# First FFN layer: gate and up in Strassen's form of seven half-size products, h in four chunks, down chunk by chunk

## The edit

In the first FFN layer, gate and up are computed together. One unit is now one 128-column tile of gate and one of up. The tokens are cut in two halves (`HALF` = 256), the features in two halves (`KH` = 4 tiles each) and the columns in up and gate, and the 2 x 2 x 2 block product is done with seven block products in place of eight (the form of Strassen and Winograd). The sums of blocks of `u` (`s3`, `s_raw` with three sums) are made once for each tile while the GLU's result comes in, and those of the weights (`t_raw` with four sums) for each unit; each sum and each raw block is split in high and low parts. Partial results that several outputs share are made in one bank and copied by ScalarE into another, on which TensorE goes on adding (`seed`). The hidden tiles come in chunks of 6, 6, 6 and 4; after each chunk four down units of two output tiles each multiply it, VectorE scales the banks by `rs` and adds them to the residual. In the last chunk the next norm's tiles are made behind each down unit. Loops of the first FFN layer are unrolled on all engines; the second FFN layer is as before.

```diff
+CHUNKS = [(0, 6), (6, 6), (12, 6), (18, 4)]
+DOWN = 4
+HALF = SEQ // 2
+KH = KT // 2
+PART = KH * P
+def chunk_units():
+    out, q = [], 0
+    for c, (first, n) in enumerate(CHUNKS):
+        out += [("S", c, j, q + j // 2) for j in range(n)]
+        out += [("D", c, d, 0) for d in range(DOWN)]
+        q += n // 2
+    return out
+UNITS = chunk_units()
...
-GLU_SPLIT_AT = (0, 2, 4, 7)
+GLU_SPLIT_AT = (0, 2)
...
+            def chunked_units(layer):
+                for n, (kind, c, j, q) in enumerate(UNITS):
+                    s, pair = n % 2, PAIR0[f"ffn{layer}"] + n // 2
+                    first, tiles = CHUNKS[c]
+                    if kind == "S":
+                        cols = slice(P * (first + j), P * (first + j) + P)
+                        sp.wait_ge(w_lo_ready[s], pair)
+                        sp.dma_start(w_raw[:, s, 0:2 * PART].rearrange("p (k n) -> p k n", k=KT),
+                                     up_v[layer][:, :, cols]).then_inc(up_loaded[s], 16)
+                        sp.dma_start(w_raw[:, s, 2 * PART:4 * PART].rearrange("p (k n) -> p k n", k=KT),
+                                     gate_v[layer][:, :, cols]).then_inc(w_loaded[s], 16)
+                    else:
+                        load_unit(s, pair, down_v[layer][:, first:first + tiles, 256 * j:256 * j + 256], tiles, 256)
+            chunked_units(0)
+            sp.wait_ge(w_used[1], PAIR0["ffn0"] + len(UNITS) // 2 - 2)
...
+            def set_banks(layer, fed):
+                for b in (0, 1, 4):
+                    open_bank(b, FREE0[f"ffn{layer}"][b])
+                    pe.matmul(bank[b][:, :], fed[:, 0, 0:P], fed[:, 0, :], start=True, stop=True)
             for i in range(2):
                 for s in range(2):
+                    if i and s:
+                        set_banks(0, g_hi)
...
+                def terms(o, wh, wl, k, hi, lo, first, end):
+                    cols = slice(P * k, P * k + P)
+                    pe.matmul(o, wh[:, cols], hi, start=first, stop=False, skip_group_check=True)
+                    pe.matmul(o, wh[:, cols], lo, start=False, stop=False, skip_group_check=True)
+                    return pe.matmul(o, wl[:, cols], hi, start=False, stop=end, skip_group_check=True)
...
+                def p7(s):
+                    for k in range(KH):
+                        early(k, 2, True)
+                        mm = terms(z_bank(s)[:, 0:HALF], *summed(s, 0), k, s3_hi[:, k, :], s3_lo[:, k, :], False, k == KH - 1)
+                    mm.then_inc(z_ready[s], 1)
...
+                def hidden_unit(s, pair, c, q, fresh):
+                    free0 = FREE0[f"ffn{layer}"]
+                    seeds0 = 3 * (HT * layer + q)
+                    pe.wait_ge(w_lo_ready[s], pair + 1)
+                    open_bank(3 * s + 1, free0[3 * s + 1] + q)
+                    p1(s, fresh)
+                    open_bank(6 + s, wide_free(layer, c, q - sum(n for _, n in CHUNKS[:c]) // 2))
+                    if fresh:
+                        p5_part(s, range(KH - 1), True)
+                        pe.wait_ge(seeded[s], seeds0 + 1)
+                        p2(s, range(KH - 1), True)
+                        p6(s, range(KH - 1), True)
+                        p5_part(s, range(KH - 1, KH), True)
+                        p2(s, range(KH - 1, KH), True)
+                        p6(s, range(KH - 1, KH), True)
+                    else:
+                        p5_part(s, range(KH), False)
+                        pe.wait_ge(seeded[s], seeds0 + 1)
+                        p6(s, range(KH), False)
+                        p2(s, range(KH), False)
+                    pe.wait_ge(seeded[s], seeds0 + 2)
+                    p7(s)
+                    p3(s)
+                    pe.wait_ge(seeded[s], seeds0 + 3)
+                    p4(s)
+                def down_unit(s, pair, c, d):
+                    first, tiles = CHUNKS[c]
+                    fills = wide_free(layer, c, tiles // 2 + d)
+                    pe.wait_ge(w_lo_ready[s], pair + 1)
+                    steps = [(m, k) for m in range(2) for k in range(tiles)]
+                    if d == 0:
+                        steps = [(m, k) for m in range(2) for k in range(tiles - 1)] + [(m, tiles - 1) for m in range(2)]
+                    for m, k in steps:
+                        if k == 0:
+                            open_bank(6 + m, fills)
+                        pe.wait_ge(h_split, FT * layer + first + k + 1)
+                        at = 256 * k + P * m
+                        mm = product(bank[6 + m][:, :], s, slice(at, at + P), hid_hi[:, k, :], hid_lo[:, k, :], k == 0, k == tiles - 1)
+                        if k == tiles - 1 and m == 0:
+                            mm.then_inc(bank_full[6], 1)
+                    mm.then_inc(w_used[s], 1)
+                for n, (kind, c, j, q) in enumerate(UNITS):
+                    s, pair = n % 2, PAIR0[f"ffn{layer}"] + n // 2
+                    if kind == "S":
+                        hidden_unit(s, pair, c, q, n == 0)
+                    else:
+                        down_unit(s, pair, c, j)
+                    if n == 0:
+                        rms_sum(norm)
+            chunked_products(0, 0)
 
 
             def head(h, first):
                 pair = h * 3 + PAIR0["ret"]
                 fill = [h * 3 + FREE0["ret"][b] for b in range(8)]
-                two_tiles(0, pair, [0, 1], fill[0:2], u_split, 8)
+                two_tiles(0, pair, [0, 1], fill[0:2], u_split, 0)
                 if first:
                     rms_sum(1)
                     rms_columns(6, FREE0["norm1"][6])
...
+                def seed(n, nth):
+                    q, s = UNITS[n][3], n % 2
+                    act.wait_ge(z_ready[s], 3 * (HT * layer + q) + nth)
+                    if nth == 2:
+                        act.wait_ge(bank_free[3 * s + 1], free0[3 * s + 1] + q)
+                        into = bank[3 * s + 1][:, 0:HALF]
+                    else:
+                        act.wait_ge(bank_free[3 * s], free0[3 * s] + q)
+                        into = bank[3 * s][:, HALF * (nth // 3):HALF * (nth // 3) + HALF]
+                    copy(into, bank[3 * s + 2][:, 0:HALF]).then_inc(seeded[s], 1)
+                def p5_copy(n):
+                    q, s = UNITS[n][3], n % 2
+                    act.wait_ge(p5_ready[s], HT * layer + q + 1)
+                    act.wait_ge(bank_free[3 * s + 1], free0[3 * s + 1] + q)
+                    copy(p5[s], bank[6 + s][:, 0:HALF]).then_inc(bank_free[6 + s], 1)
...
+                for n, (kind, c, j, q) in enumerate(UNITS):
+                    s, pair = n % 2, PAIR0[f"ffn{layer}"] + n // 2
+                    if kind == "S":
+                        if is_s(n + 1):
+                            raw_high(layer, n + 1)
+                        else:
+                            down_high(layer, n + 1)
+                        seed(n, 1)
+                        if is_s(n - 2):
+                            hidden_high(n - 2)
+                        if is_s(n + 1):
+                            sum_high(layer, n + 1, 0)
+                        p5_copy(n)
+                        seed(n, 2)
+                        if is_s(n + 1):
+                            sum_high(layer, n + 1, 1)
+                        if is_s(n - 1):
+                            silu(n - 1)
+                        seed(n, 3)
+                        if n == 0:
+                            root(0)
+                        continue
+                    if j == 0:
+                        silu(n - 1)
+                        hidden_high(n - 2)
+                        hidden_high(n - 1)
+                    if j == 2 and is_s(n + 2):
+                        raw_high(layer, n + 2)
+                    if n + 1 == len(UNITS):
+                        split_weights(0, pair + 1)
+                    elif is_s(n + 1):
+                        sum_high(layer, n + 1, 0)
+                        sum_high(layer, n + 1, 1)
+                    else:
+                        down_high(layer, n + 1)
+                    if c == len(CHUNKS) - 1:
+                        for m in range(2):
+                            act.wait_ge(x_added, KT * (len(CHUNKS) * layer + c) + 2 * j + m + 1)
+                            u_high(1, 2 * j + m, next_gain)
+                            act.wait_ge(sum_done, KT + 1 + 2 * j + m + 1)
+                            square(2 * j + m)
+                split_weights(1, PAIR0["ret"])
...
+                if t == 5:
+                    raw_high(0, 0)
+                if t == 6:
+                    sum_high(0, 0, 0)
+                    sum_high(0, 0, 1)
                 act.wait_ge(x_new, t + 1)
-                u_high(0, t, V_FFN0)
+                if t < KH:
+                    early_high(0, t, V_FFN0)
+                else:
+                    late_high(0, t, V_FFN0)
                 square(t)
-            root(0)
+                if t < KH:
+                    early_sum_high(0, t)
```

(165 more changed lines are left out.)

178 lines of the change are left out of this document (167 added, 11 removed), and 3 rows, old and new, of the table fills.

## The program it belongs to

```python
D_MODEL, SEQ, DEPTH, FFN_HIDDEN = 1024, 512, 2, 2816

def rmsnorm(x, g):
    y = x * lax.rsqrt(jnp.mean(jnp.square(x), axis=-1, keepdims=True) + NORM_EPS)
    return y * g

def swiglu(u, w_gate, w_up, w_down):
    h = jax.nn.silu(u @ w_gate) * (u @ w_up)
    return h @ w_down

for i in range(DEPTH):
    x = x + (s5_mixer if i % 2 == 0 else retention_mixer)(rmsnorm(x, ...), ...)
    x = x + swiglu(rmsnorm(x, ffn_norm[i]), ffn_w_gate[i], ffn_w_up[i], ffn_w_down[i])
return rmsnorm(x, final_norm)
```

## The kernel as it stood

| | before |
|---|---|
| median of 3 runs | 1275.67 us |
| span of the profiled execution | 1274.6 us |
| PE (TensorE matmul) busy | 1240.5 us, 97% |
| PEld (weight load, overlaps PE) busy | 1031.8 us, 81% |
| DVE (VectorE) busy | 671.5 us, 53% |
| ACT (ScalarE) busy | 463.7 us, 36% |
| POOL (GpSimd) busy | 64.5 us, 5% |
| chain of waits that ended last | PE 93%, POOL 3%, DVE 1%, ACT 1% |
| granted TensorE clock | 9 of tenths (90% or more) in all 40 slices |

### Its profile

One profiled execution on the slowest core, in us unless ns is written; L12 is line 12 of the kernel. 1 busy time (PEld: TensorE's weight loads), 2 busy tenths in 40 slices (PEclk: granted clock), 3 DMA queues, 4 the chain that ended last, 5 costly groups with the idle time before them and its releaser, 6 DMA issues.

```text
span 1274.6 us, 16378 instructions
## 1 busy us (share of the span) xinstructions
PE 1240.5 (97%) x6469; PEld 1031.8 (81%) x6469; DVE 671.5 (53%) x771; ACT 463.7 (36%) x493; POOL 64.5 (5%) x84
## 2 busy tenths in 40 slices
PE   3899999999999999999999999999999999999997
PEld 3778888888888888888888888888888888888886
DVE  8997754443444444646655465643454444444443
ACT  6555443233333333333343333422333333332232
POOL 5940000000000000000000000000000000000000
PEclk9999999999999999999999999999999999999999
DMA  5663333333323334323232133233232323323331
GB/s 116 153 123 100 99 100 99 99 99 99 99 68 90 92 91 138 108 66 108 67 99 94 45 107 99 66 99 98 67 124 77 102 92 99 99 68 91 95 109 66
DMA packets 143376, 121.31 MB, mean 95 GB/s; under 512 B 5528, under 2 KB 135632, under 8 KB 143312
## 3 DMA queue, kind: packets, MB, share of 16 engines
q1 hardware_dynamic: 141680, 118.23, 30.3%
q10 hardware_dynamic: 1664, 2.62, 1.0%
HBM read 114.29 MB, written 2.10 MB: 91 GB/s over the span
## 4 chain that ended last, share of the span: by engine, by line
PE 93%; POOL 3%; DVE 1%; ACTq 1%; ACT 1%; DMA 0%; issue 0%; SPq 0%; DVEq 0%; POOLq 0%
PE bank L738 27%; PE bank L740 27%; PE bank L739 27%; PE bank L836 2%; PE bank L837 2%; PE bank L838 2%; ACTq L443 1%; PE bank L865 1%; PE bank L866 1%; PE bank L864 1%; PE bank L634 1%; PE bank L875 1%; POOL s_pool_tmp L1699 1%; POOL s_seg_tmp L1699 0%; ACT w_raw L929 0%; PE bank L849 0%
## 5 line engine op out<-in xcount | busy, mean ns | idle before, releaser
L738 PE MATMUL bank<-u_hi,w_hi 128*128 128x512 f32 x960 | 374.9, 390 | 0.0
L740 PE MATMUL bank<-u_hi,w_lo 128*128 128x512 f32 x960 | 373.6, 389 | 0.0
L739 PE MATMUL bank<-u_lo,w_hi 128*128 128x512 f32 x960 | 373.5, 389 | 0.0
L1213 DVE TENSOR_TENSOR w_lo<-w_raw,w_hi 128x2048 fp32r<-128x2048 f32 x112 | 256.5, 2291 | 167.0 <-ACT w_hi L929 166.9
L929 ACT ACTIVATE w_hi<-w_raw 128x2048 fp32r<-128x2048 f32 x112 | 214.0, 1911 | 318.3 <-PE bank L740 314.9
L738 PEld LDWEIGHTS bank<-u_hi,w_hi 128*128 128x128 f32 x960 | 180.2, 188 | 37.9 <-issue 0.6
L739 PEld LDWEIGHTS bank<-u_lo,w_hi 128*128 128x128 f32 x960 | 180.2, 188 | 37.5 <-issue 0.5
L740 PEld LDWEIGHTS bank<-u_hi,w_lo 128*128 128x128 f32 x960 | 180.2, 188 | 37.4
L738 PE MATMUL bank<-h_hi,w_hi 128*128 128x512 f32 x352 | 136.9, 389 | 0.0
L739 PE MATMUL bank<-h_lo,w_hi 128*128 128x512 f32 x352 | 136.9, 389 | 0.0
L740 PE MATMUL bank<-h_hi,w_lo 128*128 128x512 f32 x352 | 136.9, 389 | 0.0
(11 more groups left out here) (230 smaller groups left out, 1320.1 us busy)
## 6 DMA issues: line engine op xcount, KB each, us to landing
w_raw<-in_ret_w_qkvg_dram SPq DMA_DIRECT2D x24, 1024.0 KB, 5.0
w_raw<-in_ffn_w_gate_dram SPq DMA_DIRECT2D x22, 1024.0 KB, 5.1
w_raw<-in_ffn_w_up_dram SPq DMA_DIRECT2D x22, 1024.0 KB, 5.1
w_raw<-in_ffn_w_down_dram SPq DMA_DIRECT2D x32, 704.0 KB, 4.2
w_raw<-in_ret_w_o_dram SPq DMA_DIRECT2D x8, 1024.0 KB, 5.1
w_raw<-in_s_glu_w_dram SPq DMA_DIRECT2D x4, 1024.0 KB, 4.8
s<-in_x_dram ACTq DMA_DIRECT2D x8, 256.0 KB, 7.9
s_w<-in_x_dram SPq DMA_DIRECT2D x1, 2048.0 KB, 8.9
```

Source lines behind the costliest of these rows:

```text
L738: pe.matmul(o, w_hi[w][:, w_cols], hi, start=first, stop=False)
L739: pe.matmul(o, w_hi[w][:, w_cols], lo, start=False, stop=False)
L740: return pe.matmul(o, w_lo[w][:, w_cols], hi, start=False, stop=end)
L1213: dve.tensor_tensor(w_lo[s][:, :], w_raw[:, s, :], w_hi[s][:, :].bitcast(F32), ALU.subtract).then_inc(w_lo_ready[s], 1)
```

## On the chip

New time over old: 1.0162, so slower.

| | before | after |
|---|---|---|
| median | 1275.59 us (1275.31 to 1276.12, 4 runs) | 1296.43 us (1294.83 to 1297.35, 4 runs) |
| ratio to before | 1 | 1.0162, 95% interval 1.0148 to 1.0177 |
| profiled execution | 1274.6 us | 1293.7 us |

What follows compares the result with a forecast made beforehand. TensorE was taken to bound the kernel where the change acts. Terms: -20.7 saved, +0.7 bank seeding, +1.5 turns, +15 entry, +7 last chunk, sum +3.5 us, giving 1279.2 us, range 1270 to 1288.

Steps and rivals of the forecast that it cites:

- TensorE is the limit in the steady part, by under 1 us a unit: First FFN layer's gate-and-up units: TensorE 9.94 us each, still the limit over about 9 us of VectorE work, by under 1 us.
- The new units save 20.7 us: First FFN layer's gate and up: 22 units fall from 10.88 us (48 wide matmuls) to 9.94 us (84 narrow ones).
- Entry loses 15 us: Start of the first FFN layer: VectorE's late tiles and weight sums delay the first unit's end from 154 to near 166 us.
- the reciprocal: Entry of the first FFN layer: VectorE's 3.35 us reciprocal then holds unit three; counted within the 15 us loss.
- A chunk's turn costs 0.5 us: At each chunk's turn in the first FFN layer about 0.5 us is lost, 1.5 us in all.
- The last chunk loses 7 us: Last chunk: down units of 5.4 us on TensorE beside VectorE rounds of about 6.9 us, 8.9 us at the retention layer's split.

## Afterwards

### Why the prediction was wrong

I forecast +3.5 us (1279.2 us, 1288 at most); the kernel took 1296.4 us, 20.8 us more than before. The direction was right, the size was not.

**The main cause.** In the traces the change wins 16.9 us of TensorE in the 21 gate-and-up units behind the first (0.80 us each) and loses 34.7 us where TensorE waits for the added work of VectorE and ScalarE: 16.8 us where the layer starts, 10.3 us in the down units of the first three chunks and 7.6 us in those of the last. Of the loss, 15.3 us at the start and 8.1 us in the down units are the seven-product form's, more than it wins; the rest is the chunks'. With gate and up put back to the ordinary form and only the chunks kept, the kernel took 1288.2 us: so the chunks cost 11.8 us against the kernel before, and the form 8.3 us more by the medians (9.1 us by the ratios to the kernel before, 6.0 us between the two traces). In that kernel TensorE was busy for 28.1 of the 29 us from 143 to 172 us, where it is busy for 16.1 us in the changed one.

**Point by point.**

- *TensorE is the limit in the steady part, by under 1 us a unit.* Right: 60.5 us for six units in a row, 10.08 us each, with no wait, and VectorE busy for 9.0 us of a full unit.
- *The new units save 20.7 us.* Too high by 3.1 us: 22 x 0.80 us are 17.6 us. I took 0.118 us a matmul from six matmuls of the retention layer's scores; in the new stream it was 0.120 us. With 0.2266 us at 512 columns, 256 columns are worth 0.107 us, and about 0.013 us are left which every matmul pays, wide or narrow. The form cuts the columns by an eighth (24,576 to 21,504 a unit) but raises the number from 48 to 84, so that the unit falls by 7.4% and not by 12.5%. The Trainium skill, page "TensorE: Matmul & The Clock Gate", section "Back-to-back issue gap", gives such a constant too, in N / 2.4 + 2.5 ns for isolated matmuls of N columns, and says that in a real stream the weight load shares in setting the pace. Here every matmul has a weight load of its own (7,264 of each), and the constant measured, 13 ns, is five times that of the formula: the measurement decides.
- *Entry loses 15 us.* The number came near, 16.8 us, but by luck: the first unit was to end near 166 us and the reciprocal to hold a later unit for 3.35 us. The unit ended at 172.2 us, and the reciprocal held nobody. VectorE's sums did put off TensorE's start (to 151.1 us), and the last tile's sums came at 161.6 us. What was wrong is the overlap: I had two thirds of the unit run before these sums, and of its 84 matmuls 21 did. Two things I had not seen take part in it. ScalarE makes the first copy from bank to bank only behind the last tile's work; with that copy moved ahead of it 39 matmuls ran before the sums, the stretch was 1.4 us shorter and the kernel took 2.5 us less. And TensorE runs at 1.2 GHz behind its long idle stretches; with fill-in matmuls in those waits the clock stayed full and the stretch was 1.6 us shorter. With low parts left out of VectorE's work at entry (about 6 us of it), the last tile's sums were ready 3.2 us earlier, the second unit started 3.2 us earlier and the kernel took 3.5 us less.
- *A chunk's turn costs 0.5 us.* **This is the step that failed.** It was 10.3 us in three turns, not 1.5, and 8.1 us of them are the form's, 2.2 us the chunks'. The prediction gave the term half a microsecond each without saying which wait it is, and left ScalarE's program order and the load out of the chain. In the third down unit of each of these chunks, ScalarE waits for the load of the next gate-and-up unit and for its split before it splits the next down unit, VectorE follows it, and TensorE finds its two down banks still full and idles for about 2 us each time; in the first turn half the clock cost another 1.7 us. With these two splits of ScalarE exchanged the kernel took 6.1 us less (1290.3 us), and the down units of the three chunks lost 4.5 us in place of 10.3 us.
- *The last chunk loses 7 us.* Right: 7.6 us, in rounds of 6.9 us as worked out, though the last round took 8.2 us where I had 8.9 us, and the first down unit, of which I said nothing, lost 1.9 us. With the short chunk in the third place and a full one at the end, the last chunk's down units had no wait left but one of 0.15 us, and the kernel took 4.1 us less (1284.2 us) than with the moved copy and the exchanged splits alone (1288.3 us).

Of the 17.3 us by which the forecast is too low, 8.8 us are the turns, 3.8 us the saving (16.9 us behind the first unit, where I had 20.7 us in all), 1.8 us the entry, 0.6 us the last chunk and 0.5 us the layer's later start; 1.7 us are in no row.

On the clock, the rows show 0.120 us for 256 columns at full clock and 0.213 us behind the idle 6.4 us at entry. It was not the same at every wait: of the changed kernel's three turns with waits of about 2 us, one was followed by half the clock. The Trainium skill, page "TensorE: Matmul & The Clock Gate", section "Loop structure matters more than you think", says that whether matmuls stay warm is determined by the loop nest. The trace agrees for the entry, where the order of the work leaves TensorE idle.

What stays open: the medians before and after differ by 20.8 us and the two traces by 19.1 us, so that 1.7 us are in no row shown here. Of the 16.8 us at entry, the runs moved 1.4 us by ScalarE's order, 1.6 us by the clock and 3.2 us by part of VectorE's work; that the rest is VectorE's remaining sums is read from the trace, in which VectorE works on without a pause while TensorE waits, and from the kernel with the ordinary form, where it is gone. Of the 8.1 us that the form costs in the turns, exchanging ScalarE's splits gave 5.8 us back; what the other 2.3 us wait for no run separates. The form without the chunks was not tried, because the split hidden tiles of the whole layer would lie where the sums of the form lie.

### What to carry to other kernels

A form that trades multiplications for additions is paid where the pipeline starts, turns and ends: ask at each such place which operand comes last, how many of the block products need it, and how much of the other engines' work stands ahead of it. In the ordinary form 42 of a unit's 48 matmuls read nothing of the last tile and stand ahead of those that do. Two of the seven block products read nothing of it either, and the other five need it for a quarter of their matmuls each; but the copies from bank to bank fix an order among them, and 39 of 84 matmuls stood ahead of the last tile's sums, of which 21 ran there. And a work unit of TensorE must be longer than the other engines' round beside it, counted in their program order with the loads in it; one that is shorter, as the last chunk's, costs the difference each time.

### What the runs showed of the hardware

- A float32r matmul in a stream cost 0.2266 us at 512 columns and 0.120 us at 256: half the columns are 53% of the time.
- Behind 6.4 us without work TensorE's granted clock was 0.50 for the next 4 us (0.213 us a matmul of 256 columns), even though VectorE and ScalarE were busy; with matmuls in the gap whose results nobody read, it stayed at 1.00.
- Shorter waits were not always followed by half the clock: of seven traces in which TensorE waited 2.4 to 2.5 us ahead of the retention layer, four show it at half the clock behind the wait (12.1 to 12.4 us for the first unit in place of 10.8 us), and three do not.
- A wait that the profile puts down to "issue" was a wait for VectorE to empty a bank: it shrank from 1.94 to 0.52 us when ScalarE's order was changed, with the same instructions on TensorE.
